# Hierarchical MoE tail on one core: experts reordered by their place in the group, the lower of a token's two rows gathered and added early

## The chip, the cores and the metric

The kernel runs as one program on one core of a Trainium2 chip. The metric is device time in microseconds (us) of that core. The core has five engines that run their own instruction streams: TensorE (PE, matrix products), VectorE (DVE), ScalarE (ACT), GpSimd (POOL) and SyncE (SP, here only a queue that issues DMAs); 16 DMA engines move data between the device memory (DRAM) and the on-chip memory. POOL issues the indirect DMAs, which gather rows by an index held in on-chip memory.

## The reference

One layer of a streaming encoder (attention and a gated recurrence side by side, an output projection) is followed by a hierarchical mixture of experts, a residual and a final norm. Only the last part matters here. For each of 1088 token rows (1024 of a prompt, 64 of a running stream), with t the normed row:

```
p_group = softmax(t @ w_rg + b_rg); g_top, g_idx = top_k(p_group, 1)       # 4 groups
e_top, e_idx = top_k(softmax(expert logits of group g_idx), 2)             # 4 experts in a group
gates        = g_top * e_top / sum(e_top)                                  # two gates per token
y = sum over its two experts e: gate_e * ((silu(t @ w1[e]) * (t @ w3[e])) @ w2[e])
out = rmsnorm(h + y, final_norm)
```

There are 16 experts (4 groups of 4); rows are 1024 wide, the inner width is 256. A token's two experts are always two different ones of the same group.

## The kernel before

Three phases follow one another, with a barrier of PE, ACT, DVE and POOL between them (`end_phase`, L323): the input projection, the attention and recurrence, and the experts. The change is in the third.

**Routing** (`moe_dve`, L1604 to 1717, all tiny DVE operations). The 2176 (token, expert) pairs are sorted by expert. Each expert's pairs are padded to whole tiles of 128 rows, so at most 32 tiles (`SLOT_TILES`) hold them; `slot_i` (L1690) holds, for each token, the two row numbers ("slots") of its pairs: index 0 for the expert with the higher logit, 1 for the other. `gates` has the same order. The expert number counts group first, then place in the group (L1639 to 1645).

**Expert loop** (`expert_turns`, L1295). For each of the 32 tiles s: POOL gathers its 128 token rows (L1385), PE transposes them, multiplies with w1 and w3 (each fp32 product is three passes over a high and a low part, L1539 to 1541), ACT and DVE form silu(a)*b, PE multiplies with w2 (`down`, L1553), ACT and DVE copy the two halves of the result into `y_row`, and SP stores that row tile to `y_dram` (L1342, for tile s-3 in body s). ACT makes the high parts of the weights (L1441, L1462), DVE the low parts of w1 and w3 (L1726), POOL the low part of w2 (L1404). Weights have one landing buffer; SP (L1338) and POOL (L1394) issue their loads with a condition: they move data only where the tile's expert differs from that of the tile before. Tiles 0 to 3 and 30, 31 are written out, tiles 4 to 29 run in a hardware loop of two per turn.

Behind its loop, SP loads eight of the nine residual tiles (`res`, L1355, h1 of each token), stores the last three row tiles (L1359) and, past the barrier, loads the weights of the final norm (L1362) and the ninth residual tile.

**Combine** (past the barrier). POOL waits until every row tile is stored (L1412), and then issues two gathers per token tile t (0 to 8; 128 tokens, 64 in the last): the rows of index 0 into `ya`, those of index 1 into `yb` (`fetch`, L1414). Five token tiles are fetched ahead, the others one by one between the small POOL operations of the norm (`rsqrt_mean`, L1426, two instructions at L1908 and L1911, the second waiting for the first). Per token tile DVE waits for both gathers and makes

```
x = res + ya * gate0     # L1790, 128 x 1024
x = x + yb * gate1       # L1792
```

Then ACT squares and sums x (L1502), POOL forms 1/rms (L1908, L1911), DVE multiplies by it and by the norm's weights into `y_out` (`finish`, L1783; in order: add t, then finish t-1), and SP stores it (L1370).

In what follows a(t) is the addition of the second row of token tile t, f(t) its finish.

Of the kernel before, what the change touches and what calls it, by code (L numbers as in the profile page):

```python
# [18 lines left out]
P = 128  # L19
# [22 lines left out]
SLOT_TILES = (2 * sum(MOE_ROWS) - NE) // P + NE  # L42
SLOTS = SLOT_TILES * P
NEG = -1e30
LEVELS = [1, 2, 4, 8, 16, 32, 64]
# [55 lines left out]
def hybrid_layer(nc, x_prompt, x_sample, cache_ckv, cache_krope, state_hgrn, meta_tokens, attn_norm, w_in, q_norm,  # L101
# [193 lines left out]
    FB = 4  # L295
    AHEAD = 5
    RES_LATE = len(res)
    r = Region(below_floats)
    ya = r.take(NT, D)
    fin_b = r.take(D)  # L300
    y_sq = r.take(D)
    y_stat = r.take(2, NT)
    while len(res) < NT:
        res.append(r.take(D))
    assert r.at <= moe_free[1][0]
    r = Region(moe_free[1][1])
    yb = r.take(NT, D)
    y_out = r.take(FB, D)
    assert r.at <= moe_free[2][0]
# [979 lines left out]
    WC = 4  # L1289

    def uses(j):

        return len(range(j, SLOT_TILES, UN))

    def expert_turns(eng, body):  # L1295

        turns = SLOT_TILES // UN - 1
        assert SLOT_TILES % UN == 0
        for it in range(2):
            for j in range(UN):  # L1300
                body(it, j, it == 0, False)
        with eng.Fori(2, turns) as it:
            for j in range(UN):
                body(it, j, False, False)
        for j in range(UN):
            body(turns, j, False, j == UN - 1)

# [13 lines left out]
    def moe_loads(sp):  # L1321
        sp.wait_ge(s_etab, 1)

        def body(it, j, first, last):
            s = it * UN + j
            e, new = expert(sp, s)
            rows13 = [w[0, bass.ds(e, 1)].rearrange("e (c p) f -> p (e c) f", p=P) for w in (w1, w3)]
            for c in range(WC):

                if not is_zero(s):  # L1330
                    split = sp.to_reg(WC * (s - 1) + c + 1)
                    if c == 0:
# [12 lines left out]
        def store_y(s):  # L1345
# [30 lines left out]
    def moe_pool(pool, rsqrt_mean):  # L1376
# [12 lines left out]
        def load_second(s):  # L1389
            e, new = expert(pool, s)  # L1390
            for c in range(2):
                if s:
                    pool.wait_ge(s_w2lo, 2 * s + c - 1)
                pool.dma_start(w2_in[:, c], w2[0, bass.ds(e, 1), c * P:(c + 1) * P].rearrange("e p n -> p (e n)"),  # L1394
                               cond=new).then_inc(s_w2in[c], 16)

        gather(0)
# [16 lines left out]
        def fetch(t):  # L1414

            for k, dst in enumerate((ya, yb)):
                pool.indirect_dma_start(
                    out=dst[0:MOE_ROWS[t], t, :], out_offset=None, in_=y_dram,
                    in_offset=bass.IndirectOffsetOnAxis(ap=slot_i[0:MOE_ROWS[t], k, t:t + 1], axis=0)
                    ).then_inc(s_yab[t], 16)  # L1420

        for t in range(AHEAD):
            fetch(t)
        for t in range(NT):
            R = MOE_ROWS[t]
            rsqrt_mean(y_stat[0:R, 1, t:t + 1], y_stat[0:R, 0, t:t + 1], D, s_ysq, s_yrs, t + 1)  # L1426
            if t + AHEAD < NT:
                fetch(t + AHEAD)

    def moe_act(act):  # L1430
# [66 lines left out]
        for t in range(NT):  # L1497
            R = MOE_ROWS[t]
            act.wait_ge(s_comb, t + 1)
# [104 lines left out]
    def moe_dve(dve, link):  # L1604
# [33 lines left out]

        def expert_row(k, oh, order="p (t g j) -> p t g j"):  # L1639

# [48 lines left out]
        link(dve.tensor_reduce(slot.rearrange("p (k t) -> p k t", k=2), both, AX.X, ALU.add))  # L1689
        dve.tensor_copy(slot_i, slot.rearrange("p (k t) -> p k t", k=2)).then_inc(s_slots, 1)  # L1690

# [25 lines left out]
        dve.tensor_copy(tok_i, rt[:, 23, 0:SLOT_TILES]).then_inc(s_toki, 1)  # L1717

        def split_weights(s, j):

# [24 lines left out]
        turned(0)  # L1745

        def body(it, j, first, last):
# [27 lines left out]
        dve.wait_ge(s_fin_w, 16)  # L1775
        dve.wait_ge(s_res, 16 * NT)

        def finish(t):
            R = MOE_ROWS[t]
            dve.wait_ge(s_yrs, t + 1)  # L1780
            if t >= FB:
# [4 lines left out]
        for t in range(NT):  # L1786
            R = MOE_ROWS[t]
            dve.wait_ge(s_yab[t], 32)
# [374 lines left out]
```

## Time and profile before

| what | us |
|---|---|
| median of 3 runs (lowest, highest) | 1292.75 (1292.71, 1295.85) |
| the profiled execution | 1298.12 |
| its span in the trace | 1296.3 |
| busy in the span: PE, DVE, ACT, POOL | 1109.5, 733.8, 519.5, 375.8 |
| share of PE, DVE, ACT, POOL in the chain that ended last | 58%, 10%, 7%, 3% |

The span is that of the trace, from the first to the last event; all times of rows are counted from its start. PE's busy time is the sum over the whole program; in the last 50 us PE has nothing to do. A row's "idle before, releaser" says how long an engine stood still before an instruction and what ended the wait.

### The profile page before, as it was taken

The numbers are of one execution on the slowest core, as the hardware profiler recorded it, in microseconds if no ns is written. First come the engines' busy times: TensorE is split into PE (matmuls) and PEld (weight loads), VectorE is DVE, ScalarE is ACT, GpSimd is POOL, SyncE is SP. The second block draws the span as 40 slices with busy tenths as digits, with TensorE's granted clock in tenths as the row PEclk, the third lists the DMA queues.
The fourth block names the chain that finished last, engine by engine and source line by source line (L and its number), as shares of the span: only waits on it lengthen the run. The fifth ranks groups of instructions, "written<-read, shape, count | busy, mean of one in ns | idle before, by whom it ended". The sixth has DMA issues, their size and how long they took to land.

```text
span 1296.3 us, 18361 instructions
## 1 busy us (share of the span) xinstructions
PE 1109.5 (86%) x5855; PEld 890.9 (69%) x5855; DVE 733.8 (57%) x1336; ACT 519.5 (40%) x935; POOL 375.8 (29%) x378
## 2 busy tenths in 40 slices
PE   5999999969888989999899999945999989998920
PEld 4898799934466777777777786734777767777710
DVE  4320510146666656656564654446877888777837
ACT  4434122124422232222322222305777777777712
POOL 2101400002421101101100101104665666656656
PEclk9999999979978989899989998976999999999965
DMA  7340141142777566574545453805888876764576
GB/s 266 94 151 1 58 135 48 47 105 71 287 261 257 203 211 215 195 253 151 195 146 195 146 179 138 293 33 204 272 280 286 279 273 229 262 219 168 201 253 234
DMA packets 105763, 242.82 MB, mean 187 GB/s; under 512 B 15248, under 2 KB 63840, under 8 KB 95456
## 3 DMA queue, kind: packets, MB, share of 16 engines
q0 software_dynamic: 23328, 122.17, 26.8%
q1 hardware_dynamic: 81600, 117.94, 26.6%
q10 hardware_dynamic: 768, 1.84, 0.4%
q8 instruction: 39, 0.64, 0.2%
q14 instruction: 28, 0.23, 0.1%
HBM read 243.31 MB, written 48.94 MB: 225 GB/s over the span
## 4 chain that ended last, share of the span: by engine, by line
PE 58%; DVE 10%; issue 9%; DMA 9%; ACT 7%; POOL 3%; SPq 2%; POOLq 1%; DVEq 0%; ACTq 0%
DMA below<-in_w 6%; PE ps L1003 6%; PE ps L875 4%; PE ps L893 4%; PE ps L2055 4%; PE ps L2056 4%; PE ps L2057 4%; DVE low L1726 3%; PE ps L962 3%; PE ps L1041 3%; PE ps L1042 3%; PE ps L1045 3%; PE ps L2050 2%; PE ps L2049 2%; PE ps L2051 2%
## 5 line engine op out<-in xcount | busy, mean ns | idle before, releaser
L1726 DVE TENSOR_TENSOR low<-below,high 128x1024 fp32r<-128x1024 f32 x128 | 196.3, 1582 | 68.2 <-ACT high L1441 60.7
L1404 POOL TENSOR_TENSOR low<-below,high 128x1024 fp32r<-128x1024 f32 x64 | 147.4, 2321 | 102.7 <-ACT high L1462 102.7
L1539 PE MATMUL ps<-high 128*128 128x512 f32 x384 | 156.8, 408 | 17.2 <-DVE low L1736 12.4
L1541 PE MATMUL ps<-high,low 128*128 128x512 f32 x384 | 151.9, 396 | 0.0
L1540 PE MATMUL ps<-low,high 128*128 128x512 f32 x384 | 151.7, 395 | 0.0
L1441 ACT ACTIVATE high<-below 128x1024 fp32r<-128x1024 f32 x128 | 129.2, 1052 | 42.1 <-DMA below<-in_w 42.1
L612 ACT ACTIVATE arena<-ps 128x512 f32<-128x512 f32 (+8 forms) x100 | 51.7, 527 | 194.9 <-PE ps L875 194.4
L875 PE MATMUL ps<-arena 128*128 128x128 f32 (+4 forms) x613 | 96.6, 282 | 11.6 <-ACT arena L855 3.4
L758 POOL DMA_DIRECT2D high<-wo_dram x34 | 18.6, 547 | 300.4 <-PE ps L1045 289.7
L1539 PEld LDWEIGHTS ps<-high 128*128 128x128 f32 x384 | 73.2, 191 | 37.7 <-issue 19.7
L1908 POOL TENSOR_SCALAR arena<-arena 128x1 f32<-128x1 f32 (+5 forms) x38 | 13.4, 353 | 285.6 <-ACT arena L833 123.7
L893 PE MATMUL ps<-arena 128*128 128x64 f32 (+2 forms) x624 | 84.3, 271 | 10.8 <-ACT arena L612 4.5
L875 PEld LDWEIGHTS ps<-arena 128*128 128x128 f32 (+4 forms) x613 | 74.5, 154 | 26.2 <-issue 14.0
L1003 PE MATMUL ps<-arena 96*128 96x512 f32 (+3 forms) x192 | 86.9, 567 | 6.3 <-ACT arena L849 6.3
L893 PEld LDWEIGHTS ps<-arena 128*128 128x128 f32 (+2 forms) x624 | 77.7, 191 | 16.7 <-ACT arena L612 8.9
L849 ACT ACTIVATE arena<-ps,arena 80x320 f32<-80x320 f32 (+8 forms) x72 | 51.3, 713 | 89.2 <-DVE arena L1210 87.8
L2055 PE MATMUL ps<-high 128*128 128x512 f32 (+3 forms) x216 | 83.8, 388 | 3.2 <-DVE low L2097 3.2
L1541 PEld LDWEIGHTS ps<-high,low 128*128 128x128 f32 x384 | 73.2, 191 | 16.1
L2056 PE MATMUL ps<-low,high 128*128 128x512 f32 (+3 forms) x216 | 83.1, 385 | 0.0
L2057 PE MATMUL ps<-high,low 128*128 128x512 f32 (+3 forms) x216 | 82.8, 383 | 0.0
L1540 PEld LDWEIGHTS ps<-low,high 128*128 128x128 f32 x384 | 73.3, 191 | 13.7
L1462 ACT ACTIVATE high<-below 128x1024 fp32r<-128x1024 f32 x64 | 65.2, 1055 | 5.4 <-DMA below<-in_w 5.4
(228 smaller groups left out, 2256.2 us busy)
## 6 DMA issues: line engine op xcount, KB each, us to landing
below<-in_w SPq DMA_DIRECT2D x256, 256.0 KB
high<-wo_dram POOLq DMA_DIRECT2D x36, 1024.0 KB, 5.3
low<-wo_dram POOLq DMA_DIRECT2D x36, 1024.0 KB, 7.6
below<-in_w POOLq DMA_DIRECT2D x64, 512.0 KB
y_dram<-arena SPq DMA_DIRECT2D x32, 512.0 KB
arena<-in_x_prompt SPq DMA_DIRECT2D x15, 512.0 KB
below<-in_w_in SPq DMA_DIRECT2D x14, 512.0 KB, 7.6
out<-arena SPq DMA_DIRECT2D x9, 512.0 KB, 4.5
```

Of the source, the lines that this page charges most:

```text
L875: ins = pe.transpose(ps[0:width, 4 + g % 2, n * P:n * P + rows], src, ident[0:rows, 0:rows])
L893: ins = pe.matmul(ps[0:R, 6, hd * VD:(hd + 1) * VD], p_t[0:w, ip % 2, n, 0:R], v_rows[0:w, kb, hd * VD:(hd + 1) * VD], start=hd == 0 and g ...
L1003: ins = pe.matmul(ps[0:R, bank + n // 512, 0:m], q_t[0:QD, hd, 0:R], k_t[0:QD, hd, n:n + m], start=True, stop=True)
L1404: pool.tensor_tensor(w2_lo[s % UN][:, c], w2_in[:, c], w2_hi[s % UN][:, c].bitcast(F32), ALU.subtract).then_inc(s_w2lo, 1)
L1441: act.activation(chunk(w13_hi[j], c), chunk(w13_in, c), ACT.Copy).then_inc(s_w13hi, 1)
L1539: pe.matmul(out, x_hi, w_hi, start=start, stop=False)
L1540: pe.matmul(out, x_hi, w_lo, start=False, stop=False)
L1541: return pe.matmul(out, x_lo, w_hi, start=False, stop=stop)
L1726: dve.tensor_tensor(chunk(w13_lo[j], c), chunk(w13_in, c), chunk(w13_hi[j], c).bitcast(F32), ALU.subtract).then_inc(s_w13lo, 1)
L2055: pe.matmul(out, x_hi[:, kc, toks], wh[:, kc, 0:nn], start=kc == 0, stop=False)
L2056: pe.matmul(out, x_hi[:, kc, toks], wl[:, kc, 0:nn], start=False, stop=False)
L2057: ins = pe.matmul(out, x_lo[:, kc, toks], wh[:, kc, 0:nn], start=False, stop=kc == KC - 1)
```

## The change

- The experts are sorted by place in the group first, then group: the weights are reordered so on the host, and the one-hot rows (`expert_row`) with them. The lower slot of a token is then in one of the first 12 experts of 16, and these fill at most 28 tiles (`EARLY`), whatever the routing.
- DVE's new `order_pairs` (12 small operations, behind the first tile's transposes) makes `slot_i` the lower and the higher slot of each token, and swaps the gates with them.
- SP loads all nine residual tiles in body 28, behind the store of tile 25, instead of behind the loop and past the barrier. Tiles 28 and 29 are written out for that, so the hardware loop ends at tile 27.
- POOL gathers the rows of the lower slot inside the loop: once tiles 0 to 27 are stored, five token tiles before the w2 low parts of tile 31, four behind them. They go to nine buffers that are free by then (two of routing scratch, the others the weight parts of even tiles, after the w1/w3 product of tile 30).
- DVE adds them to the residual: token tiles 0 and 1 before its last copy (y half of tile 31), 2 to 8 behind it, after signalling the barrier and before waiting for it.
- Past the barrier POOL issues only the nine gathers of the higher slot, all before the first norm operation. DVE's a(t) no longer follows a first addition, and f(t-5) follows a(t) (`LAG`). There are six output buffers in place of four.

```diff
+EARLY = (2 * sum(MOE_ROWS) + (P - 1) * (NE - NG)) // P
...
-        with eng.Fori(2, turns) as it:
+        with eng.Fori(2, turns - 1) as it:
...
+        for it in (turns - 1, turns):
+            for j in range(UN):
+                body(it, j, False, it == turns and j == UN - 1)
...
# moe_loads (SP), end of body
+            if isinstance(s, int) and s == EARLY:
+                sp.wait_ge(s_h1st, 16 * NT)
+                sp.wait_ge(s_slots, 2)
+                for t in range(NT):
+                    load_res(t)
...
-        sp.wait_ge(s_h1st, 16 * NT)
-        for t in range(RES_LATE):
-            load_res(t)
...
-        for t in range(RES_LATE, NT):
-            load_res(t)
...
# moe_pool
+        def fetch_first(tiles):
+            for t in tiles:
+                if t == 0:
+                    pool.wait_ge(s_slots, 2)
+                    for j in range(UN):
+                        pool.wait_ge(s_yst[j], 16 * len(range(j, EARLY, UN)))
+                if t == 2:
+                    pool.wait_ge(s_mh, SLOT_TILES - 1)
+                fetch(0, t, ya[t])
...
+            if s == SLOT_TILES - 2:
+                fetch_first(range(5))
+        fetch_first(range(5, NT))
         end_phase(pool, 2)
         for j in range(UN):
             pool.wait_ge(s_yst[j], 16 * uses(j))
...
-        for t in range(AHEAD):
-            fetch(t)
+        for t in range(NT):
+            fetch(1, t, yb[:, t, :])
         for t in range(NT):
             R = MOE_ROWS[t]
             rsqrt_mean(y_stat[0:R, 1, t:t + 1], y_stat[0:R, 0, t:t + 1], D, s_ysq, s_yrs, t + 1)
-            if t + AHEAD < NT:
-                fetch(t + AHEAD)
...
# moe_dve
-        expert_row(15, oh_b, "p (g j t) -> p t g j").then_inc(s_cnt, 1)
+        expert_row(15, oh_b, "p (j g t) -> p t g j").then_inc(s_cnt, 1)
...
+        def order_pairs():
+            one, two = rt[:, 10, 0:NT], rt[:, 10, NT:2 * NT]
+            first, a, b = (rt[:, 11, k * NT:(k + 1) * NT] for k in range(3))
+            dve.tensor_tensor(rt[:, 9, 0:NT], one, two, ALU.min)
+            dve.tensor_tensor(rt[:, 9, NT:2 * NT], one, two, ALU.max)
+            link(dve.tensor_tensor(first, one, two, ALU.is_lt))
+            dve.tensor_copy(slot_i, rt[:, 9, 0:2 * NT].rearrange("p (k t) -> p k t", k=2)).then_inc(s_slots, 1)
...
+        def first_adds(tiles):
+            for t in tiles:
+                R = MOE_ROWS[t]
+                if t == 0:
+                    dve.wait_ge(s_slots, 2)
+                    dve.wait_ge(s_res, 16 * NT)
+                dve.wait_ge(s_yab[t], 16)
+                dve.scalar_tensor_tensor(out=res[t][0:R, :], in0=ya[t][0:R, :], scalar=gates[0:R, 0, t:t + 1],
+                                         in1=res[t][0:R, :], op0=ALU.mult, op1=ALU.add).then_inc(s_comb, 1)
...
+        first_adds(range(2))
         free_last(dve)
         y_half(SLOT_TILES - 1, (SLOT_TILES - 1) % UN)
-        end_phase(dve, 2)
+        dve.drain().then_inc(phase_end, 1)
+        first_adds(range(2, NT))
+        dve.wait_ge(phase_end, 4 * 3)
...
             dve.wait_ge(s_yab[t], 32)
-            x = res[t][0:R, :]
-            link(dve.scalar_tensor_tensor(out=x, in0=ya[0:R, t, :], scalar=gates[0:R, 0, t:t + 1], in1=x,
-                                          op0=ALU.mult, op1=ALU.add))
-            dve.scalar_tensor_tensor(out=x, in0=yb[0:R, t, :], scalar=gates[0:R, 1, t:t + 1], in1=x,
-                                     op0=ALU.mult, op1=ALU.add).then_inc(s_comb, 1)
-            if t:
-                finish(t - 1)
-        finish(NT - 1)
+            dve.scalar_tensor_tensor(out=res[t][0:R, :], in0=yb[0:R, t, :], scalar=gates[0:R, 1, t:t + 1],
+                                     in1=res[t][0:R, :], op0=ALU.mult, op1=ALU.add).then_inc(s_comb, 1)
+            if t >= LAG:
+                finish(t - LAG)
+        for t in range(NT - LAG, NT):
+            finish(t)
...
# kernel(), on the host
+        if name in ("w1", "w2", "w3"):
+            a = np.ascontiguousarray(a.reshape(1, NG, EG, *a.shape[2:]).swapaxes(1, 2).reshape(a.shape))
```

## Rows read from the trace of the kernel before

**Rows 1.** Busy time by stretch: us, PE, PEld, DVE, ACT, POOL (instructions), PEclk, DMA share, GB/s.
```profile
1200.00:1230.00 30.00, 27.69 (x133) 21.79 (x132) 25.98 (x27) 22.64 (x32) 17.10 (x14) 1.00 0.49 188
...
1250.00:1297.00 47.00, 0.00 (x0) 0.00 (x0) 33.87 (x27) 10.34 (x18) 30.90 (x33) 0.50 0.76 269
```
**Rows 2.** Chain that ended last, from 1241 us: start us, us, what.
```profile
1241.89 2.90 DMA y_dram<-arena
...
1245.62 0.96 POOL arena L1417
...
1277.19 0.57 POOL arena L1911
...
1291.63 1.28 DVE arena L1783
```
**Rows 3.** Timeline of DVE in the tail: start us, us, engine, line, operation [idle before].
```profile
1241.12 0.69 DVE L1741 COPY arena<-ps 128x512 f32<-128x512 f32 x1 [3.21 <-PE ps L1541]
1252.30 1.29 DVE L1790 SCALAR_TENSOR_TENSOR arena<-arena 128x1024 f32<-128x1024 f32 x1 [10.48 <-DMA arena<-y_dram,arena]
...
1255.31 1.29 DVE L1790 SCALAR_TENSOR_TENSOR arena<-arena 128x1024 f32<-128x1024 f32 x1 [0.40 <-DMA arena<-y_dram,arena]
...
1260.87 1.28 DVE L1790 SCALAR_TENSOR_TENSOR arena<-arena 128x1024 f32<-128x1024 f32 x1
1262.19 1.28 DVE L1792 SCALAR_TENSOR_TENSOR arena<-arena 128x1024 f32<-128x1024 f32 x1
...
1278.98 1.28 DVE L1790 SCALAR_TENSOR_TENSOR arena<-arena 128x1024 f32<-128x1024 f32 x1
1280.30 1.28 DVE L1792 SCALAR_TENSOR_TENSOR arena<-arena 128x1024 f32<-128x1024 f32 x1
```
**Rows 4.** Timeline of POOL, last tiles and tail.
```profile
1223.92 0.04 POOL L1394 DMA_DIRECT2D below<-in_w  x1 [0.38 <-POOL low L1404]
1229.17 3.95 POOL L1404 TENSOR_TENSOR low<-below,high 128x1024 fp32r<-128x1024 f32 x2 [5.20 <-ACT high L1462]
...
1246.88 0.94 POOL L1417 DMA_INDIRECT arena<-y_dram,arena  x1 [0.30 <-issue]
...
1259.82 2.02 POOL L1417 DMA_INDIRECT arena<-y_dram,arena  x1 [0.18 <-issue]
1262.15 0.95 POOL L1417 DMA_INDIRECT arena<-y_dram,arena  x1 [0.30 <-issue]
...
1278.33 0.79 POOL L1908 TENSOR_SCALAR arena<-arena 128x1 f32<-128x1 f32 x1 [0.58 <-ACT arena L1502]
1279.20 1.47 POOL L1911 TENSOR_TENSOR arena<-arena 128x1 f32<-128x1 f32 x1
```
**Rows 5.** Timeline of PE: the first down product of tile 31.
```profile
1238.02 0.47 PE L1539 MATMUL ps<-high 128*128 128x512 f32 x1 [1.31 <-DVE low L1766]
```
**Rows 6.** Timeline of POOL in the expert loop: a w2 load that moves data, and one that is skipped.
```profile
1007.86 0.59 POOL L1394 DMA_DIRECT2D below<-in_w  x1
...
1016.89 0.04 POOL L1394 DMA_DIRECT2D below<-in_w  x1
```
**Rows 7.** Timeline of ACT: the silu of tiles 11, 14 and 16.
```profile
1018.54 0.36 ACT L1476 ACTIVATE arena<-ps 128x256 f32<-128x256 f32 x1
...
1051.70 0.38 ACT L1476 ACTIVATE arena<-ps 128x256 f32<-128x256 f32 x1
...
1072.84 0.39 ACT L1476 ACTIVATE arena<-ps 128x256 f32<-128x256 f32 x1
```
**Rows 8.** Timeline of SP's queue: w1/w3 loads of tile 29 (skipped), residual loads.
```profile
1190.34 5.32 SPq L1338 DMA_DIRECT2D below<-in_w  x8
...
1218.90 4.89 SPq L1351 DMA_DIRECT2D arena<-h_dram  x8
```
**Rows 9.** Timeline of DVE: a small routing operation; the first weight split of tile 1.
```profile
868.94 0.21 DVE L1653 RECIPROCAL arena<-arena 128x9 f32<-128x9 f32 x1
...
894.92 6.44 DVE L1726 TENSOR_TENSOR low<-below,high 128x1024 fp32r<-128x1024 f32 x4 [2.03 <-ACT high L1441]
```

More of the change, by code:

```diff
@@ L294, in hybrid_layer @@
             at += D
-    FB = 4
-    AHEAD = 5
-    RES_LATE = len(res)
-    r = Region(below_floats)
-    ya = r.take(NT, D)
+    FB = 6
+    LAG = 5
+    r = Region(hg_base)
+    res.append(r.take(D))
+    ya = [r.take(D) for _ in range(2)]
+    assert len(res) == NT and r.at <= hg_base + 24 * NT * NE
+    r = Region(below_floats)
+    ya += [r.take(D) for _ in range(4)]
+    yb = r.take(NT, D)
+    assert r.at <= moe_free[1][0]
+    r = Region(moe_free[1][1])
+    ya += [r.take(D) for _ in range(NT - len(ya))]
+    r = Region(moe_free[1][1] + KC * 2 * FF)
+    y_out = r.take(FB, D)
     fin_b = r.take(D)
@@ L302, in hybrid_layer @@
     y_stat = r.take(2, NT)
[L303 to L308, printed above, removed]
     assert r.at <= moe_free[2][0]
@@ L1289, in hybrid_layer @@
     WC = 4
+    assert EARLY == SLOT_TILES - 4 and EARLY % UN == 0
     def uses(j):
@@ L1301, in expert_turns @@
                 body(it, j, it == 0, False)
-        with eng.Fori(2, turns) as it:
+        with eng.Fori(2, turns - 1) as it:
             for j in range(UN):
                 body(it, j, False, False)
-        for j in range(UN):
-            body(turns, j, False, j == UN - 1)
+        for it in (turns - 1, turns):
+            for j in range(UN):
+                body(it, j, False, it == turns and j == UN - 1)
     def is_zero(s):
@@ L1395, in load_second, with fetch @@
                                cond=new).then_inc(s_w2in[c], 16)
+        def fetch(k, t, to):
+            pool.indirect_dma_start(
+                out=to[0:MOE_ROWS[t]], out_offset=None, in_=y_dram[0:SLOTS if k else EARLY * P],
+                in_offset=bass.IndirectOffsetOnAxis(ap=slot_i[0:MOE_ROWS[t], k, t:t + 1], axis=0)
+                ).then_inc(s_yab[t], 16)
+        def fetch_first(tiles):
[7 more added lines that the diff above has]
+                fetch(0, t, ya[t])
         gather(0)
@@ L1412, in moe_pool @@
             pool.wait_ge(s_yst[j], 16 * uses(j))
[L1414 to L1420, printed above, removed]
-        for t in range(AHEAD):
-            fetch(t)
+        for t in range(NT):
+            fetch(1, t, yb[:, t, :])
         for t in range(NT):
@@ L1498, in moe_act @@
             R = MOE_ROWS[t]
-            act.wait_ge(s_comb, t + 1)
+            act.wait_ge(s_comb, NT + t + 1)
             if t:
@@ L1637, in moe_dve, with expert_row @@
         link(dve.tensor_tensor(oh_b, oh_1, oh_2, ALU.add))
-        def expert_row(k, oh, order="p (t g j) -> p t g j"):
+        def expert_row(k, oh, order="p (t j g) -> p t g j"):
             return dve.tensor_tensor(rt[:, k, :].rearrange(order, t=NT, g=NG),
@@ L1689, in moe_dve @@
         link(dve.tensor_reduce(slot.rearrange("p (k t) -> p k t", k=2), both, AX.X, ALU.add))
-        dve.tensor_copy(slot_i, slot.rearrange("p (k t) -> p k t", k=2)).then_inc(s_slots, 1)
+        dve.tensor_copy(rt[:, 10, 0:2 * NT], slot)
         def wide(x):
@@ L1717, in moe_dve @@
         dve.tensor_copy(tok_i, rt[:, 23, 0:SLOT_TILES]).then_inc(s_toki, 1)
+        def order_pairs():
[5 more added lines that the diff above has]
+            dve.tensor_copy(slot_i, rt[:, 9, 0:2 * NT].rearrange("p (k t) -> p k t", k=2)).then_inc(s_slots, 1)
+            dve.tensor_tensor(a, first, gates[:, 0, :], ALU.mult)
+            link(dve.tensor_tensor(b, first, gates[:, 1, :], ALU.mult))
+            dve.tensor_tensor(gates[:, 0, :], gates[:, 0, :], a, ALU.subtract)
+            link(dve.tensor_tensor(gates[:, 1, :], gates[:, 1, :], b, ALU.subtract))
+            link(dve.tensor_tensor(a, a, gates[:, 1, :], ALU.add))
+            link(dve.tensor_tensor(b, b, gates[:, 0, :], ALU.add))
+            dve.tensor_copy(gates[:, 0, :], a)
+            dve.tensor_copy(gates[:, 1, :], b).then_inc(s_slots, 1)
         def split_weights(s, j):
@@ L1745, in moe_dve @@
         turned(0)
+        order_pairs()
         def body(it, j, first, last):
@@ L1770, in moe_dve @@
         expert_turns(dve, body)
+        first_adds(range(2))
         free_last(dve)
         y_half(SLOT_TILES - 1, (SLOT_TILES - 1) % UN)
-        end_phase(dve, 2)
-        dve.wait_ge(s_fin_w, 16)
-        dve.wait_ge(s_res, 16 * NT)
+        dve.drain().then_inc(phase_end, 1)
+        first_adds(range(2, NT))
+        dve.wait_ge(phase_end, 4 * 3)
         def finish(t):
             R = MOE_ROWS[t]
+            if t == 0:
+                dve.wait_ge(s_fin_w, 16)
             dve.wait_ge(s_yrs, t + 1)
@@ L1787, in moe_dve @@
             R = MOE_ROWS[t]
+            dve.wait_ge(s_comb, t + 1)
             dve.wait_ge(s_yab[t], 32)
-            x = res[t][0:R, :]
-            link(dve.scalar_tensor_tensor(out=x, in0=ya[0:R, t, :], scalar=gates[0:R, 0, t:t + 1], in1=x,
-                                          op0=ALU.mult, op1=ALU.add))
-            dve.scalar_tensor_tensor(out=x, in0=yb[0:R, t, :], scalar=gates[0:R, 1, t:t + 1], in1=x,
-                                     op0=ALU.mult, op1=ALU.add).then_inc(s_comb, 1)
-            if t:
-                finish(t - 1)
-        finish(NT - 1)
+            dve.scalar_tensor_tensor(out=res[t][0:R, :], in0=yb[0:R, t, :], scalar=gates[0:R, 1, t:t + 1],
[4 more added lines that the diff above has]
+            finish(t)
     N_OUT = 2
```

## The prediction

> **What bounds the kernel now.** I read the busy time by stretch first, then the chain that ended last, then the timelines of the engines in the stretch that the change rewrites. In the last tiles of the expert loop PE works 27.7 of 30 us at full clock; past 1250 us it has nothing left, and DVE and POOL share the work [rows 1]. So the program ends with a tail of about 55 us that no product covers: from the last copy of DVE at 1241.12 to the span's end at 1296.3. The chain in it goes through the store of the last row tile (2.90 us), then through POOL's gathers, and only at the very end through DVE and POOL in turn [rows 2]. The reader should see that POOL's 18 gathers (from 1245.62 on) set the pace of the tail, and that the first addition waits for two of them until 1252.30 [rows 3].
>
> One thing decides the prices below. A POOL instruction that starts while DVE runs one of its 128x1024 additions does not finish before that addition is over. The TENSOR_SCALAR of 1278.33 ends at 1279.12, when the DVE instruction before L1790 has just made way; the next one, of 1279.20, ends at 1280.67, which is 0.41 behind the end (1280.26) of L1790 at 1278.98 [rows 3, 4]. Alone the same instruction takes 0.57 [rows 2]. A gather takes 0.94 alone, 2.02 where it starts at the head of an addition, and 0.95 where it starts in the gap between two (1262.15, with an addition from 1262.19 on that still takes 1.28) [rows 3, 4].
>
> The Trainium skill, page "SBUF — State Buffer", section "Who interferes with whom", gives the rule: a VectorE instruction with two inputs in SBUF and a GpSimd instruction that reads SBUF exclude each other, and whoever is second blocks fully until the first is over. The stall at 1279.20 agrees with it, the gather at 1262.15 does not: it ran beside an addition and neither grew. By that rule gathers and additions would alternate; what this gives is the second rival.
>
> **The change, part by part** (all in the times of the profiled execution).
>
> *Loop order.* Which tiles load new weights can be read from the price of the w2 load, about 0.59 us where it moves data and 0.04 where not (one row of each kind, of 64 [rows 6]). It moves data for tiles 0, 2, 3, 5, 7, 8, 9, 11, 13, 14 and every second one to 26, 16 in all, so the experts have 2 1 2 2, 1 1 2 2, 1 2 2 2, 2 2 2 1 tiles. Sorted by place first that is 2 1 1 2, 1 1 2 2, 2 2 2 2, 2 2 2 1: loads at 0, 2, 3, 4, 6, 7, 8, 10 and every second one to 26. A load right behind a load costs extra: tiles 11 to 14 take 33.16 for load, load, none, against 21.14 for load, none [rows 7], so 33.16 - 1.5 x 21.14 = 1.5 us. Four tiles are such before and four after; the two runs of three now stand closer. I take 0, with -1.5 to +1.5 for the range. Tiles 27 to 31 load nothing in either, and the first 12 experts end with tile 19, long before 28.
>
> *order_pairs.* Twelve operations of about 0.21 [rows 9], half of them waiting for the one before: 1.3 us pipelined to 2.5 in a row, in a gap where DVE waits 2.03 for ACT before it splits tile 1 [rows 9]. 0 to 0.5; I take 0.3. The cast it moves costs the same as the copy left in its place. Writing out two more tiles adds no work: 0.
>
> *Residual loads.* Eight take SP 4.89 us [rows 8], nine 5.5. They now stand ahead of the loads of tile 29, which move no data and usually go from 1190.34 to 1195.7 as the splits of tile 28 finish. SP comes to them at about 1193, so the last still goes at 1195.7. If the skipped loads had to wait in their queue behind 4.5 MB (two gathers of 0.5 MB each land 3.0 us apart in time [rows 3], 1.5 each, so some 13 us), they would be 4 us late. No row shows a skipped load held so; 0 to 4, I take 0, as ACT wants them half a tile later. Loads behind the loop cost nothing before, so nothing is gained there but the ninth.
>
> *Early gathers on POOL.* POOL is free behind its load at 1223.92 and began the w2 low parts of tile 31 at 1229.17, after 5.20 us of waiting [rows 4]. Its new waits (tile 27 stored, product of tile 30 done) have passed by then. Five gathers from 1224.7, the first at the 2.02 of a stalled one, as DVE still splits, the others at 0.94 + 0.30 [rows 4], end at 1231.7; the low parts take 3.95, to 1235.7. PE wants them for the down product at 1238.02 [rows 5]: 2.3 us of slack stay, cost 0. Without that cover every us of POOL would go straight into the last store. The other four end near 1241, and POOL's barrier signal is not late.
>
> *First additions.* Token tiles 0 and 1 take 2 x 1.28, in the 3.21 us in which DVE waits for PE before its last copy [rows 3]: 0. The other seven run from 1241.9 to 1250.5 (7 x 1.20 when back to back, f(t) and additions starting 1.20 apart). Nothing wants DVE before the first late gather lands. Their cover is that wait of 10.48 us [rows 3].
>
> *The last store.* 1241.89 plus 2.90 [rows 2], before in nearly idle DMA engines. Now the last early gathers are still landing: none to two of them share the engines, 0 to 3.0 us. I take 1.0, nearer to none because they were issued from 1236 on. POOL then starts at 1246.6 in place of 1245.62.
>
> *Late gathers.* Nine at 1.25 (0.94 + 0.30 [rows 4]), as they can slip into the gaps between additions: POOL is free at 1258. Two landed 6.7 us after their start, and the next two 3.0 later [rows 2, 3]: one lands after 5.2 us, at 1251.8, and then one every 1.5. So a(t) starts at 1251.8 + 1.5 t; a(5) ends at 1260.6.
>
> *Norm and finish.* The first norm's two POOL instructions start at 1258; the second is caught by a(5) and ends 0.41 behind it: f(0) at 1261.0. From here f and a alternate while additions last, and POOL needs two DVE instructions per norm: 1.20 + 1.28 + 0.41 = 2.9 from one f to the next. That gives f(3) at 1269.7. Then DVE only waits for POOL: 1.28 + 0.05 + 0.08 + 0.57 = 2.0 per tile, f(8) at 1279.7. Before, f(8) started at 1291.63 [rows 2] and the span ended 4.7 later; now it ends at 1284.4.
>
> **Sum:** 1296.3 - 1284.4 = 11.9 off, 0.3 back for order_pairs, 0.2 for the rest: -11.4. The profiled execution took 1298.12, its span 1296.3; it stands 5.4 above the median of the runs. On the median: 1292.75 - 11.4 = 1281.3.
>
> **The rivals.** About 0.3% (3.9 us) is what a measurement of this kernel can tell from no change.
>
> 1. *DVE sets the pace.* If the norm's small instructions find gaps, f(0) to f(8) and the three additions between are back to back: 11 x 1.20 = 13.2, f(8) at 1274.2, end 1278.9: -17.4 + 0.5, or 1275.9. For it: in the trace f follows the norm by 0.02, and waits of DVE for it are short. Against it: the rows of 1278.33 and 1279.20, with DVE busy throughout.
>
> 2. *Gathers and additions alternate.* With 2.02 + 0.30 = 2.32 per gather everywhere, five end at 1236.3, the low parts at 1240.3, four more at 1249.6, the nine late ones at 1270.5. All additions are done by then; f(0) comes 0.9 later, 8 x 2.0 and 4.7: end 1292.1, -4.2 + 0.5, or 1289.0. This is what the rule would give. Against it: 0.95 at 1262.15.
>
> 3. *Slower: the price p of a gather under DVE.* Eighteen then stand in line with the low parts, and the end is 1224.7 + 18 p + 3.95 + 0.9 + 16 + 4.7 = 1250.2 + 18 p. It decides from p = 2.56 on; at 3.0 it gives 1304.2, +7.9 and 0.5, or 1301.2. For it: the first and last gathers now run beside DVE. Against it: no row is above 2.32, and DVE runs out of additions when gathers are late.
>
> 4. *The cover in the loop is gone:* loads of tile 29 late by 4, runs of loads 1.5. Of 11.4 some 6 remain: 1287.
>
> 5. That the change doesn't do what it says (lower rows not stored in time) is excluded by the tile counts above: they end with tile 19.
>
> **Chances and range.** Forecast 0.53, rival 1 0.22, rival 2 0.10 (a gain of 3.75, within 0.3%), rival 3 0.04, rival 4 0.11 (nearly all of it still over 0.3%). Faster 0.85, same 0.11, slower 0.04. The range goes from rival 1 less 1.4 for the loop (1274.5) to rival 2 (1289.0).
>
> **What would show it.** Right: nine gathers after the last store about 1.25 apart; first a(t) near 1252; f(0) near 1261; f 2.9 apart, then 2.0, each released by POOL's second norm instruction; f(8) near 1280. DVE's last y copy still near 1241 with two additions before it, and PE's last down product not waiting for POOL. Wrong: f back to back (rival 1); gathers of 2 us (rival 2 or 3); a last y copy later than 1243, or tiles 28 to 31 more than 10.6 apart (rival 4).

## The result, and the profile after

| what | before | after |
|---|---|---|
| median of 20 runs each, us | 1295.78 (1292.71 to 1300.14) | 1289.42 (1283.87 to 1295.27) |
| ratio, 95% interval | | 0.9946 (0.9935 to 0.9957) |
| span of the profiled execution, us | 1296.3 | 1286.4 |
| last copy of DVE to the end, us | 55.2 | 46.2 |
| silu of tile 0 to silu of tile 31, us | 332.8 | 338.5 |

The change gains 0.54%, or 7.0 us (5.6 to 8.4; the two medians alone lie 6.4 apart). It is faster, as forecast, but by less than the forecast 11.4 us, and the median of 1289.42 lies just outside the range (high end 1289.0).

The two spans must not be subtracted: 9.9 us lie between them, but 6.7 us of that had passed before the first new instruction ran (DVE's first weight split of tile 0 starts at 876.37 after, 883.03 before). Among the 70 executions of the kernel before that were timed beside the experiments the time went from 1288 to 1306 us, and the longer ones mostly had the lower mean granted clock of TensorE (0.928 to 0.940; 0.930 in the profiled one). So I compare stage by stage, each from a mark inside it. Tile 0 has silu at 894.40 and tile 31 at 1232.90 (timeline of ACT, after), against 901.04 and 1233.80: the loop is 5.7 us longer. The tail, from the start of DVE's last copy on, is 9.0 us shorter, at 46.2.

How the tail looks now. The timeline of DVE after (columns as in [rows 3]; L1776 is the y copy, L1786 the first addition, L1839 the addition a, L1832 the finish f):
```profile
1236.93 2.47 DVE L1786 SCALAR_TENSOR_TENSOR arena<-arena 128x1024 f32<-128x1024 f32 x2
1240.19 0.69 DVE L1776 COPY arena<-ps 128x512 f32<-128x512 f32 x1 [0.79 <-PE ps L1559]
1241.02 8.45 DVE L1786 SCALAR_TENSOR_TENSOR arena<-arena 128x1024 f32<-128x1024 f32 x7
1255.86 1.29 DVE L1839 SCALAR_TENSOR_TENSOR arena<-arena 128x1024 f32<-128x1024 f32 x1 [6.39 <-DMA arena<-y_dram,arena]
1257.51 5.24 DVE L1839 SCALAR_TENSOR_TENSOR arena<-arena 128x1024 f32<-128x1024 f32 x4 [0.36 <-DMA arena<-y_dram,arena]
...
1264.41 1.28 DVE L1832 SCALAR_TENSOR_TENSOR arena<-arena 128x1024 f32<-128x1024 f32 x1
...
1266.80 1.28 DVE L1832 SCALAR_TENSOR_TENSOR arena<-arena 128x1024 f32<-128x1024 f32 x1
...
1273.57 1.28 DVE L1832 SCALAR_TENSOR_TENSOR arena<-arena 128x1024 f32<-128x1024 f32 x1 [0.72 <-POOL arena L1959]
...
1281.57 1.28 DVE L1832 SCALAR_TENSOR_TENSOR arena<-arena 64x1024 f32<-64x1024 f32 x1 [0.71 <-POOL arena L1959]
```
Two first additions fit in ahead of the last copy, whose wait for PE is down to 0.79 from 3.21 [rows 3]; seven follow at once. Then DVE stands idle for 6.39 us, until the first late gather lands. The same on POOL (L1406 is a gather, L1429 the w2 low part, L1956 and L1959 the norm):
```profile
1223.87 1.79 POOL L1406 DMA_INDIRECT arena<-y_dram,arena  x1 [0.83 <-issue]
...
1229.70 0.94 POOL L1406 DMA_INDIRECT arena<-y_dram,arena  x1 [0.30 <-issue]
1230.65 3.97 POOL L1429 TENSOR_TENSOR low<-below,high 128x1024 fp32r<-128x1024 f32 x2
1234.77 0.96 POOL L1406 DMA_INDIRECT arena<-y_dram,arena  x1 [0.16 <-issue]
...
1239.32 0.90 POOL L1406 DMA_INDIRECT arena<-y_dram,arena  x1 [0.30 <-issue]
1250.10 0.94 POOL L1406 DMA_INDIRECT arena<-y_dram,arena  x1 [9.88 <-POOLq L329]
...
1256.32 1.64 POOL L1406 DMA_INDIRECT arena<-y_dram,arena  x1 [0.31 <-issue]
1258.26 1.35 POOL L1406 DMA_INDIRECT arena<-y_dram,arena  x1 [0.30 <-issue]
...
1273.62 1.28 POOL L1956 TENSOR_SCALAR arena<-arena 128x1 f32<-128x1 f32 x1
1274.99 0.55 POOL L1959 TENSOR_TENSOR arena<-arena 128x1 f32<-128x1 f32 x1
```
The row to stop at is the one of 1250.10. Its releaser is not the store of the last row tile, as it was before (12.50 us of waiting, up to 1245.62 [rows 2]), but POOLq L329: POOL's own drain at the barrier (`drain` in `end_phase`, ahead of POOL's signal). The late gathers start 9.9 us behind the last copy; before, POOL started 4.5 behind it.

### The profile page after: what moved, and what is told of

Read it like the earlier page. It is cut to its first block, busy times and chain, and to the rows that moved or that the text cites. A ratio compares the mean times of both kernels' runs of the same rounds, so it can differ in the third digit from the quotient of the medians.

```text
span 1286.4 us, 18334 instructions
## 1 busy us (share of the span) xinstructions
PE 1104.2 (86%) x5855; PEld 888.5 (69%) x5855; DVE 734.0 (57%) x1348; ACT 519.3 (40%) x935; POOL 376.3 (29%) x378
## 4 chain that ended last, share of the span: by engine, by line
PE 56%; DMA 11%; DVE 10%; issue 9%; ACT 6%; POOL 4%; SPq 2%; POOLq 1%; ACTq 0%; DVEq 0%
DMA below<-in_w 8%; PE ps L1007 6%; PE ps L879 4%; PE ps L897 4%; PE ps L2103 4%; PE ps L2105 4%; PE ps L2104 4%; PE ps L966 3%; DVE low L1761 3%; PE ps L1045 3%; PE ps L1046 3%; PE ps L1049 3%; PE ps L2098 3%; PE ps L2097 3%; PE ps L2099 2%
## 5 line engine op out<-in xcount | busy, mean ns | idle before, releaser
L1761 DVE TENSOR_TENSOR low<-below,high 128x1024 fp32r<-128x1024 f32 x128 | 192.1, 1547 | 72.9 <-ACT high L1459 59.7
L1429 POOL TENSOR_TENSOR low<-below,high 128x1024 fp32r<-128x1024 f32 x64 | 146.5, 2307 | 105.9 <-ACT high L1480 105.9
L879 PE MATMUL ps<-arena 128*128 128x128 f32 (+4 forms) x613 | 96.7, 282 | 12.1 <-ACT arena L859 3.4
L1956 POOL TENSOR_SCALAR arena<-arena 128x1 f32<-128x1 f32 (+5 forms) x38 | 19.1, 502 | 275.5 <-ACT arena L837 118.8
L1007 PE MATMUL ps<-arena 96*128 96x512 f32 (+3 forms) x192 | 84.2, 552 | 6.3 <-ACT arena L853 6.3
```

Source lines behind the costliest of these rows:

```text
L879: ins = pe.transpose(ps[0:width, 4 + g % 2, n * P:n * P + rows], src, ident[0:rows, 0:rows])
L1007: ins = pe.matmul(ps[0:R, bank + n // 512, 0:m], q_t[0:QD, hd, 0:R], k_t[0:QD, hd, n:n + m], start=True, stop=True)
L1761: dve.tensor_tensor(chunk(w13_lo[j], c), chunk(w13_in, c), chunk(w13_hi[j], c).bitcast(F32), ALU.subtract).then_inc(s_w13lo, 1)
```

## The experiments

Four theories were to be told apart: the late start comes from the drain behind early gathers (*drain*); it comes from the store that shares the DMA engines with them (*cover*: what is issued early in the loop is not free); GpSimd's norm sets the pace of the finish (*pace*); the new order of the experts costs time in the loop (*order*). Each experiment's kernel was profiled once; the ratios are to the kernel before, timed on the same chip. In the comparisons the tail is counted from DVE's last copy to the end of the span, the loop from the first silu to the last.

**1. The order of the experts alone** (order_alone): the kernel before, with nothing of the change but the sort.
```diff
# the kernel before
-        expert_row(15, oh_b, "p (g j t) -> p t g j").then_inc(s_cnt, 1)
+        expert_row(15, oh_b, "p (j g t) -> p t g j").then_inc(s_cnt, 1)
# and the weights reordered on the host, as in the change
```


> The kernel before, with only the experts' order changed (place first, then group; weights reordered on the host). In the one profile of each kernel so far, the silu of tile 0 to that of tile 31 took 332.8 us before and 338.5 us after, 4.9 of the 5.7 between tiles 0 and 13, where the loads of new weights stand closer. Theory 'order': this is the order's doing, so the kernel is slower than before by about 5 us (ratio 1.004) and the loop takes about 338. Rival 'noise': the order costs nothing (ratio 1.000, within 1 us) and the loop takes 333 again, as the prediction had it (0, between -1.5 and +1.5).

Measured: ratio 1.001 (0.9989 to 1.0032), tail 55.0. In the profile the loop takes 340.5 against 332.8; in the times no difference is seen, +1.3 us with an interval from -1.4 to +4.1. The profiled execution was the slowest of the twelve (1305.05, median 1294.8), so its loop is not that of a usual run.

**2. All of the change but the sort** (group_first): the lower slot is then not always among the first 28 tiles; with these inputs it is.
```diff
-        expert_row(15, oh_b, "p (j g t) -> p t g j").then_inc(s_cnt, 1)
+        expert_row(15, oh_b, "p (g j t) -> p t g j").then_inc(s_cnt, 1)
# expert_row's default alike, no reordering on the host
```


> The changed kernel with the old order of experts (group first) and everything else kept. The lower slots still lie in stored tiles with these inputs, because the last used tile is 26. Theory 'order': about 5 us faster than the changed kernel, some 11 us faster than the one before (ratio 0.991), loop 333 us. Rival 'noise': as the changed kernel, ratio 0.995, and no difference in the loop.

Measured: 0.9953 (0.9929 to 0.9977), tail 46.6, loop 336.0. The gain is the tail's; the sort as such adds none.

**3. No drain of POOL at the last barrier** (no_pool_drain): POOL doesn't signal it, it only waits for the others. So that nothing is shared, late gathers count on other semaphores.
```diff
-        end_phase(pool, 2)
+        pool.wait_ge(phase_end, 11)
# the other engines and SP wait for 11 in place of 12
```


> The changed kernel with GpSimd's drain and signal taken out of the last barrier (the other three engines' signals remain, GpSimd still waits for them; the late gathers count on semaphores of their own). In the changed kernel's profile GpSimd's last early gather is issued by 1240.2, the last row tile's store lands at about 1246.8, and the late gathers start at 1250.1, when the barrier opens. Theory 'drain': the barrier then opens at about 1241.5, the late gathers start 0.8 us behind the landed store, 2.5 us earlier, and the whole is 2.5 us faster than the changed kernel (ratio to before about 0.9925). Rival: another engine's signal holds the barrier, and nothing moves (0.9945).

Measured: 0.9973 (0.9953 to 0.9993), tail 48.7: no faster than the change (the intervals just overlap). Timeline of POOL of this kernel (last early gather, first late ones):
```profile
1241.54 0.90 POOL L1407 DMA_INDIRECT arena<-y_dram,arena  x1 [0.30 <-issue]
1251.27 1.27 POOL L1407 DMA_INDIRECT arena<-y_dram,arena  x1 [8.82 <-DMA y_dram<-arena]
...
1258.50 1.82 POOL L1407 DMA_INDIRECT arena<-y_dram,arena  x1 [0.30 <-issue]
```
With the drain gone POOL waits nearly as long, for the store, which takes 7.3 us here and 6.0 in the change. The first late gather comes 8.8 behind the copy in place of 9.9, and gives that back at once: it and more of the others now run beside DVE's additions, and the nine take 14.1 us in place of 12.1. *Drain* as the only cause falls. What the drain is worth can't be read from this kernel's end, as POOL's drain at the end of the program grew instead (duration ns min/median/max, of the change and of this kernel):
```profile
L2185 POOLq DRAIN  x1: 1393/1393/1393, 1280.9 to 1280.9; - x1
```
```profile
L2188 POOLq DRAIN  x1: 7376/7376/7376, 1283.5 to 1283.5; - x1
```
It ends at 1290.9, 0.2 us before the span does, and f(8) stands only 0.3 us later behind the copy than in the change (41.7 against 41.4). Most of the 2.5 us by which the tail is longer are this last drain.

**4. The seven additions behind the barrier** (adds_behind), so that DVE is idle while POOL drains.
```diff
         dve.drain().then_inc(phase_end, 1)
-        first_adds(range(2, NT))
         dve.wait_ge(phase_end, 4 * 3)
+        first_adds(range(2, NT))
```


> The changed kernel with the seven later first additions (token tiles 2 to 8) moved behind VectorE's wait for the barrier, so that none of them runs while GpSimd drains. Theory 'drain waits for data': GpSimd's drain waits for its four last early gathers, ends some 9 us after the last of them as before, the late gathers start where they did, and the seven additions (8.4 us) now stand in front of the second ones: 0 to 3 us slower than the changed kernel. Rival 'drain waits for VectorE': the drain was held by the additions, it ends some 5 us after the last gather (as in the kernel before, where it ended about 5 us after GpSimd's last instruction), the barrier opens near 1245.5, and the late gathers start about 2.5 us earlier, right behind the landed store.

Measured: 0.9978 (0.9955 to 1.0001), tail 46.7. Timelines of DVE and POOL of this kernel:
```profile
1248.67 8.63 DVE L1786 SCALAR_TENSOR_TENSOR arena<-arena 128x1024 f32<-128x1024 f32 x7 [8.47 <-POOLq L329]
```
```profile
1238.60 0.90 POOL L1406 DMA_INDIRECT arena<-y_dram,arena  x1 [0.30 <-issue]
1249.50 1.27 POOL L1406 DMA_INDIRECT arena<-y_dram,arena  x1 [9.99 <-POOLq L329]
```
The gap between the last early gather and the first late one is the same (9.99 against 9.88), though DVE does nothing in it. So additions beside the drain don't hold it up. That the additions lie behind it costs only 0.5 us of the tail in this profile, as DVE otherwise waits for gathers; in the times this kernel is 4.1 us behind the change (0.9978 against 0.9946), with intervals that just overlap.

**5. GpSimd's norm in one instruction** (norm_one): ACT makes mean + eps, POOL only the power.
```diff
# POOL
-            rsqrt_mean(y_stat[0:R, 1, t:t + 1], y_stat[0:R, 0, t:t + 1], D, s_ysq, s_yrs, t + 1)
+            pool.wait_ge(s_ysq, 2 * t + 2)
+            pool.tensor_tensor(y_stat[0:R, 1, t:t + 1], y_stat[0:R, 0, t:t + 1], neg_half[0:R, 0:1],
+                               ALU.pow).then_inc(s_yrs, 1)
# ACT, behind its square
+            act.wait_ge(s_ysq, 2 * t + 1)
+            act.activation(y_stat[0:R, 0, t:t + 1], y_stat[0:R, 0, t:t + 1], ACT.Copy, bias=EPS,
+                           scale=1.0 / D).then_inc(s_ysq, 1)
```


> The changed kernel with the norm's first small step (times 1/1024, plus eps) taken from GpSimd to ScalarE, behind its sum of squares, so that GpSimd has one instruction per token tile in place of two. In the changed kernel f(0) starts 24.2 us behind the start of VectorE's last copy, f(4) to f(8) are 2.0 apart, f(8) starts at 41.4 and the span ends at 46.2. Theory 'GpSimd's two instructions set the pace': f(0) at about 23, f 2.4 apart while second additions alternate, then 1.3 apart, f(8) at about 36.5, end 41.3: 5 us faster than the changed kernel (ratio to before about 0.9905). Rival 'VectorE and the sums set the pace': f stays 2.0 apart and at most 1 us is gained.

Measured: 0.9929 (0.9905 to 0.9953), tail 41.9, 4.3 less than after (the times give 2.2, with intervals that overlap). Timeline of DVE of this kernel:
```profile
1271.29 1.27 DVE L1844 SCALAR_TENSOR_TENSOR arena<-arena 64x1024 f32<-64x1024 f32 x1
1272.49 7.25 DVE L1837 SCALAR_TENSOR_TENSOR arena<-arena 128x1024 f32<-128x1024 f32 x6
```
The last six f, 2.0 apart after, stand here back to back in one row. *Pace* is shown: two POOL instructions for each f set the 2.0, and DVE takes over when there is one.

**6. Both together** (norm_one_group_first): experiment 5 in the order of experiment 2.

> The same with the old order of experts (group first). Tail as in the kernel with one norm instruction (end about 41.3 us behind the last copy). Theory 'order': the loop from the silu of tile 0 to that of tile 31 takes 333 to 336 us, against 338 to 342 with place first, and the whole is some 3 to 5 us faster than its sibling. Rival 'noise': the loops of the two agree within 2 us, and so do the times.

Measured: 0.9918 (0.9888 to 0.9948), loop 337.1, tail 43.5. Beside experiment 5 (loop 340.3) the loop is 3.2 us shorter in the profile and the time the same within its interval. Here the first late gather comes 11.2 behind the copy and not 9.6, which is the 1.6 us by which the tail is longer: the last early gather lands 8.2 us behind its issue and not 6.6, and the drain ends 3.0 behind that in both.

**7. Four of the nine early gathers moved behind the barrier** (four_late), so that nothing flies beside the last store.
```diff
-        fetch_first(range(5, NT))
         end_phase(pool, 2)
...
-        for t in range(NT):
+        for t in range(5):
+            fetch(1, t, yb[:, t, :])
+        for t in range(5, NT):
+            fetch(0, t, ya[t])
             fetch(1, t, yb[:, t, :])
# DVE adds those four just before their a(t)
```


> The changed kernel with the first gathers and first additions of token tiles 5 to 8 put back behind the barrier (13 gathers there in place of 9). Theory 'give-back': the four gathers behind the low parts of tile 31 are still moving 1.8 MB when the last row tile is stored, so that store lands about 7 us after its issue in place of 2.9, and GpSimd's drain ends 9 us behind them; without them the late gathers start about 4.6 us behind the last copy in place of 9.9, the 13 of them end at about 22 as the nine did, and the total is that of the changed kernel within 1 us. Rival 'cover', as the prediction had it: the four were free where they stood, and putting them back costs 4 x 1.25 = 5 us.

Measured: 0.9966 (0.9945 to 0.9988), tail 47.7. Timeline of POOL of this kernel:
```profile
1237.03 3.96 POOL L1429 TENSOR_TENSOR low<-below,high 128x1024 fp32r<-128x1024 f32 x2
1252.24 0.95 POOL L1406 DMA_INDIRECT arena<-y_dram,arena  x1 [11.25 <-DMA y_dram<-arena]
```
Now POOL is released by the store again and starts 5.7 behind the copy, 4.2 sooner than after. Thirteen gathers in place of nine should cost four times 1.25, or 5.0, if the early ones were free; the tail grows by 1.5. So 3.5 us of the 5.0 that the four early gathers save are given back at the barrier (the times agree: 2.6 us behind the change, with overlapping intervals). *Cover* is shown, in the sense that the last store and the drain pay for it. Even here the last store takes 4.1 us and not 2.9, with the early gathers landed 3.9 us before it; why stays open.

**8. Loads spread out** (order_spread): groups in the order 3, 1, 0, 2 (weights and both routers permuted alike), so that no two runs of three loads stand close.

> The changed kernel with the groups renumbered (3, 1, 0, 2; router columns and weights permuted on the host), still place first. With these inputs the loads of new weights then fall on tiles 0, 2, 3, 5, 6, 8, 9, 10, 12, ... in place of 0, 2, 3, 4, 6, 7, 8, 10, ...: no two runs of three close together. Theory 'clusters': loads that come in close runs are bound by their transfer, and the loop falls from 338 to 342 us to about 335, with most of the difference before tile 13 (147 to 142). Rival 'place': what costs is not the runs of loads, and the loop stays at 338 to 342. Second rival 'noise': loops of one kernel differ by as much from run to run.

Measured: 0.9947 (0.9927 to 0.9967); loop 340.5, tail 45.3. The loop is no shorter, and its first 13 intervals take 146.0 against 147.1 after: this speaks against runs that stand close together as what makes the new order longer.

**9. Early gathers sooner** (gathers_sooner): experiment 5, and two gathers in tile 29, five in tile 30, two behind.
```diff
+            if s == SLOT_TILES - 3:
+                fetch_first(range(2))
             if s == SLOT_TILES - 2:
-                fetch_first(range(5))
-        fetch_first(range(5, NT))
+                fetch_first(range(2, 7))
+        fetch_first(range(7, NT))
```


> The kernel with one norm instruction on GpSimd, with the early gathers one tile sooner: token tiles 0 and 1 in the turn of tile 29, 2 to 6 in that of tile 30, and only 7 and 8 (0.75 MB) behind the low parts of tile 31. Theory 'give-back': the last row tile's store then meets less traffic and GpSimd's drain ends sooner, 9 us behind the last early gather: the late gathers start about 7.4 us behind the last copy in place of 9.6, and the tail ends at about 39.7 in place of 41.9, 2 us faster than the kernel with one norm instruction (ratio to before about 0.991). Rival 'loop pays': the two sooner gathers hold up GpSimd's low parts of tile 30 and the loop ends 2 us later, so that nothing is gained; or the drain takes as long whatever moves, and the late gathers still start at 9.6.

Measured: 0.9889 (0.9864 to 0.9914), tail 39.6, 2.3 less than experiment 5. Timeline of POOL of this kernel:
```profile
1238.34 0.90 POOL L1406 DMA_INDIRECT arena<-y_dram,arena  x1 [0.30 <-issue]
1248.80 1.33 POOL L1406 DMA_INDIRECT arena<-y_dram,arena  x1 [9.56 <-POOLq L329]
```
The gap behind the last early gather is still 9.56 us; but that gather now ends 3.2 us ahead of DVE's last copy (1242.42), not level with it, so the first late one starts 6.4 behind the copy. The drain still ends 1.4 us behind the landing of the last store. This version beats both kernels: 14.4 us under the one before, 1284.2 against 1298.62 on the same chip.

**10. Experts of one tile last in their group** (ones_last; weights and expert router permuted alike): loads behind loads come late in the loop.
```diff
+        places = np.array([[0, 2, 3, 1], [2, 3, 0, 1], [1, 2, 3, 0], [0, 1, 2, 3]]) + 4 * np.arange(4)[:, None]
         if name in ("w1", "w2", "w3"):
+            a = np.ascontiguousarray(a[:, places.T.reshape(-1)])
```


> The changed kernel with the experts of each group renumbered so that, with these inputs, the four experts of the last place have one tile each: loads of new weights fall on every second tile from 0 to 18, then on 19, 21, 23, 24, 25 and 26. Theory 'runs of loads': the first 13 tiles run at the 10.7 us of alternating tiles (silu 0 to silu 13 about 141 us, against 145 to 149 of the other place-first kernels), and the price is paid behind tile 18, so the loop stays near 339. Rival 'early loads': only runs near the loop's start cost, because nothing has been loaded ahead there, and the loop falls to 333 to 335. Second rival: the order by place costs in itself, and silu 0 to 13 stays at 145 or more.

Measured: 0.9904 (0.9879 to 0.9929); the first 13 intervals take 142.6, as in the kernel before (142.2), and the whole loop 340.0. The last 18 take 197.4, against 191.4 after. So in the profiles loads right behind loads have a price, and taking them out of the first part only moves it to the last; that is one profile. The times don't fit it: this kernel is 5.5 us faster than the change (0.9904 against 0.9946, intervals apart, on another chip), with a tail that is no shorter (46.8). Where that comes from is open.

## Why the prediction was wrong

The plan of the tail held, and so did most terms. The failing step is the start of the late gathers: **the last store**, whose delay was put at 1.0 us and measured 3.1, and **POOL's barrier signal**, which was put at nothing ("not late") and held POOL for 2.3 us more. The base and perhaps the loop order added to the miss.

*The last store and the start of the late gathers: failed.* The prediction took 1.0 us for the store's delay, with 0 to 3.0 as bounds, and put the late gathers 5.5 behind the copy (POOL at 1246.6). They started 9.9 behind: 5.4 later than before, outside the bounds. The working said that none to two gathers share the engines with the store, as they were issued from 1236 on. In fact three of the four were still landing when the store was issued: they took 6.0 to 7.8 us to land, where the prediction counted with 5.2 for one (operation and duration ns, then issue to landing of the four):
```profile
L1406 POOL DMA_INDIRECT arena<-y_dram,arena x4: 897/946/1741, 1234.8 to 1239.3; - x4
...
DMA to landing us min/median/max: 6.0/7.1/7.8
```
Busy time by stretch after (columns as in [rows 1]):
```profile
1235.00:1240.00 5.00, 3.69 (x17) 2.62 (x15) 3.51 (x4) 0.87 (x2) 4.09 (x4) 1.00 0.78 251
1240.00:1245.00 5.00, 0.08 (x1) 0.00 (x0) 4.67 (x5) 0.60 (x1) 0.22 (x1) 0.83 1.01 372
1245.00:1250.00 5.00, 0.00 (x0) 0.00 (x0) 4.47 (x4) 0.00 (x0) 0.00 (x0) 0.50 0.07 26
```
The last store is issued at 1241.0, into a stretch in which the 16 engines are full (share 1.01). The last three stores of row tiles, after:
```profile
L1368 SPq DMA_DIRECT2D y_dram<-arena x3: 332/333/354, 1228.2 to 1241.0; - x3
...
DMA to landing us min/median/max: 5.6/6.0/6.8
```
In order of issue they take 6.8, 5.6 and 6.0, against 2.90 for the last one before [rows 2]. The last one lands at 1246.95, so by the store alone POOL would have started near 1247.8 (0.8 behind the landing, as before), 7.6 behind the copy. In the Trainium skill, page "DMA: Bandwidth & Descriptors", section "Queues, rings and completion order", each DMA engine takes turns between the queues that have work, packet by packet; the late store fits that, but no run here shows the turns themselves.

The second half was put at nothing: the prediction said "POOL's barrier signal is not late". The drains of POOL, before and after (duration ns min/median/max, first and last start):
```profile
L325 POOLq DRAIN  x3: 1390/7885/8365, 166.3 to 1230.1; - x3
```
```profile
L329 POOLq DRAIN  x3: 1390/7883/20082, 166.5 to 1229.2; - x3
```
Before, the last drain ended at 1238.5 (1230.1 + 8.4), 5.3 us behind the last low part (1231.13 + 2.00), and nobody waited for it. After, it ended at 1249.2 (1229.15 + 20.08), 9.0 us behind the last gather's issue (1240.22) and 2.3 behind the landing of the store, and POOL waited for it, with the DMA engines nearly idle (share 0.07 from 1245 on). It ended 3.0 us behind the landing of that gather, at 1246.2, and so it did in every kernel that kept the drain right behind early gathers (see the last section). Experiments 3, 4 and 7 separate the parts: without the drain POOL still waits for the store (8.8), without the four gathers for the store alone (5.7). Both waits have one cause, gathers that are issued up to the moment of the last copy.

*What it cost in the end.* From 4.4 us late at the first late gather, f(0) became 4.3 late (24.2 behind the copy, forecast 19.9). The next steps gave 1.5 back: f(8) is 2.8 late (41.4, forecast 38.6), the end 2.9 (46.2, forecast 43.3). The tail became 9.0 us shorter where 11.9 were forecast.

*Norm and finish: right in kind, a little too dear.* f(0) to f(3) are 2.39 apart (forecast 2.9): f and a go back to back on DVE, 1.20 each. The 0.41 that the second norm instruction ends behind an f was not to be added, since the next norm starts at once, inside the addition that runs then, and ends with it. From f(4) on they are 2.00 apart exactly as forecast, each released by L1959, with POOL's 0.5 us TENSOR_SCALAR stretched to 1.28 by the f beside it. Experiment 5 removes this.

*Late gathers: price right, with stalls.* Unstalled ones take 0.94 + 0.30; of nine, two take 1.64 and 1.35, and all nine 12.1 us (forecast 11.3). **Rival 2** needed 2.32 each, or 20.9, and falls. **Rival 3** lived on the same price. **Rival 1**, DVE without a gap, held from f(0) to f(3) and falls at the 2.0 from there on; experiment 5 shows what it would have brought.

*Early gathers on POOL, first additions: right.* The five end at 1230.64, the low parts at 1234.62, the additions ahead of the copy take 2.47, and the last copy stands 7.29 behind the last silu, against 7.32 before. No part of this was on the path.

*Residual loads: right at 0.* Queue of SP after:
```profile
1186.21 5.54 SPq L1363 DMA_DIRECT2D arena<-h_dram  x9
1193.79 2.01 SPq L1345 DMA_DIRECT2D below<-in_w  x8
```
The nine take 5.54 (forecast 5.5), the skipped loads of tile 29 follow in 2.0 in place of 5.3 [rows 8], and tiles 27 to 31 are still 10.45 to 10.64 apart. **Rival 4** falls in its first half.

*order_pairs: mis-sized, at no visible cost.* The twelve operations take 5.2 us (DVE, 886.27 to 891.44), not 1.3 to 2.5, as two of them take 1.88 and 1.97. Tile 0 still has silu 18.0 us behind its first weight split, as before, and tile 1 9.7 behind that against 9.5.

*Loop order: 0 (-1.5 to +1.5) not borne out, and not settled.* The loop is longer by 5.7 us in the profile after. Three profiles with the experts group first give 332.8, 336.0 and 337.1, nine with the place first 338.0 to 341.9: without overlap, but with only 0.9 us between the two groups, and one profile of each kernel. The timed pairs, place first less group first, give less: +1.3 (-1.4 to +4.1) for the sort alone, -0.9 with the change (0.9946 against 0.9953) and +1.4 with one norm instruction (0.9929 against 0.9918), each within its noise. Experiments 8 and 10 speak against two forms of the cause (runs close together; runs early in the loop). What is left open is why the profiles show some 5 us and the times nothing that is clear of noise.

*The sum against the median.* The forecast is 8.1 us under the median after. Of these 3.0 come from the base, as the median of 20 runs of the kernel before is 1295.78 where three had 1292.75; 2.9 from the tail; the remaining 2.2 are what the loop has to explain, inside what either reading of the order allows. With the base of 20 runs the same range would have reached 1292.0 and held the 1289.42. That the median lies outside is thus the doing of a base from three runs as much as of the store; the error in the store and the drain is there either way.

## What to carry to other kernels

Work that is moved ahead of a barrier is only free if the barrier doesn't wait for it: look at what is still in flight when the last item that others need is sent, and at the drain of the engine that issued it, which here ended 3.0 us behind the landing of its last gather. Put prefetches so early that they land before the last store; the same nine gathers some 3 us sooner made the tail 2.3 us shorter. And when a wait has gone, look at what sets the pace behind it: one tiny instruction less per row tile on GpSimd made the tail 4.3 us shorter.

## What the hardware showed that was not expected

- A drain of GpSimd behind gathers ended 3.0 us after the last of them had landed. In the eight kernels that kept the drain right behind early gathers, that gather landed 6.0 (experiment 8) to 8.2 us (experiment 6) behind its issue, the drain ended 3.03 to 3.04 us behind the landing in each, and the gap from the last early gather to the first late one went with it, from 9.0 to 11.1 us, with DVE busy in it or idle. With no gather in flight, in the kernel before, the drain ended 5.3 us behind the last computing instruction. What it does in the 3.0 us is not shown.
- The last 512 KB store took 2.90 us to land before and 6.0 after (7.3 in experiment 3, 7.8 in experiment 6), beside gathers.
- In the Trainium skill, page "SBUF — State Buffer", section "Who interferes with whom", a VectorE instruction with two inputs in SBUF and a GpSimd instruction that reads SBUF exclude each other. The norm's instructions agree (0.5 us alone, 1.28 beside an f). Gathers agree in part only: started under an addition they take up to 1.82, started in a gap 0.94 to 1.00, beside the next one.
